# Modulation sums on VectorE, reordered first loads and FFN beginnings in a two-layer flow-matching step

## The chip, the cores and the metric

One core of a Trainium2 chip runs one launch of the kernel. The metric is the device time of the launch in microseconds, lower is better. The other cores are idle.

## The reference

Two layers, each of them an FFN half-step, a mixer and a second FFN half-step, on 640 token columns: 512 latent tokens (group 0) and 128 context tokens (group 1). Each group has its own modulation vectors, nine per layer, of 1024 values:

```python
mod = silu(c) @ w_mod[l] + b_mod[l]          # c or c_ctx; 9 * 1024 values
h = _rmsnorm(x, p["norm_ffn1"]) * (1 + sc1) + sh1
x = x + 0.5 * g1 * _swiglu(h, p["w_ffn1_gate"], p["w_ffn1_up"], p["w_ffn1_down"])
h = _rmsnorm(x, p["norm_mix"]) * (1 + sc2) + sh2
m, ckv_n, krope = _mixer(h, p, tables, ctx_ckv, ctx_krope)
x = x + g2 * m
h = _rmsnorm(x, p["norm_ffn2"]) * (1 + sc3) + sh3
x = x + 0.5 * g3 * _swiglu(h, p["w_ffn2_gate"], p["w_ffn2_up"], p["w_ffn2_down"])
```

`_swiglu` is `(silu(h @ wg) * (h @ wu)) @ wd` with a hidden width of 2816. All is fp32. The mixer (a Fourier part and latent attention) isn't touched by the change.

## The kernel before, in words

**Layout.** Activations stand with features on the 128 partitions: x is 8 tiles of 128x640. A product of fp32 accuracy is made of three products of rounded halves (whi x hi, whi x lo, wlo x hi), so every weight and every activation is split into hi (a ScalarE copy that rounds) and lo (a VectorE subtraction).

**An FFN** (four in all, `ffn_step`, the same name on each engine's program) has 22 pairs of one gate tile and one up tile, in four chunks of 6, 5, 6 and 5 pairs. A chunk is an up phase (its pairs) and a down phase (eight down tiles over the a tiles of the chunk, `down_tiles`, L709). The document calls a chunk's down phase a 6-tile or 5-tile chunk. Gate and up of a pair are made together by seven products of half width, P1 to P7 (`cycle`, L687), in the manner of Strassen and Winograd: on weights (units 0 to 6, some of them sums that GpSimd makes in `weight_sums`, L535), on h and on differences of h (t_hi, t_lo, made in `split_h` and `split_differences`). The order of the products is P1 P2 P6 P5 P7, P1 of the next pair, P4 P3. VectorE adds the banks (c11, u2, u3, c22, c21, c12).

**Loads** all stand in one program of SyncE (`ffn_loads`, L451), which waits and issues in order. Raw buffers are in twos: pairs (1 MB), down tiles (384 or 320 KB, `down_load`, L440) and modulation weights `wm` (512 KB in one or two pieces, `mod_load`, L425). A down tile goes: load, ScalarE's `hi_down` (L1083), VectorE's `lo_down` (L1626), TensorE's `tile` (L723). In VectorE's down loop (L1746) iteration k waits for tile k, updates x with it and makes lo_down of tile k+3.

**Modulation vectors** are made during the FFNs. A vector has 8 loads of 128x1024. A load step (`mod_product`, L611) is four products 128x32 by 128x256 on TensorE with the silu of c as weights. After the eighth ScalarE copies the row (`mod_copy`), TensorE turns it (`mod_turn`) and VectorE adds the bias (`mod_add`). `mod_slots` (L132) deals the loads out, one to a pair or down tile, two to the pairs of the first chunk: 48 loads in the first FFN, 24, 48 and 8 in the others. `mod_load` for load n+2 waits until n is used:

```python
sp.wait_ge(s_wmused, n - 1)
```

**Before the first FFN** two vectors are made from 16 own buffers (`wm_start`), whose 24 loads ScalarE's program issues (L1455), while SyncE loads x and the first two pairs. Then come eight squares for the norm, h with its differences, and the first weights (L1466 to L1479 on ScalarE, L1984 to L2001 on VectorE).

## Time and profile before

| | us |
|---|---|
| runs, median of 3 | 2870.26 (2869.45 to 2870.42) |
| the execution profiled | 2868.66 |
| its span | 2866.8 |
| TensorE busy | 2721.6 (95%) |
| VectorE busy | 1919.2 (67%) |
| ScalarE busy | 1209.0 (42%) |
| GpSimd busy | 635.1 (22%) |
| DMA, mean | 95 GB/s |

The page is read from the busy shares to the waits: an engine at 95% bounds the kernel on the mean, but a stage can have another bound. In the rows PE is TensorE, DVE VectorE, ACT ScalarE, POOL GpSimd, and SPq SyncE's queue of issues. A row of a timeline gives start, length, engine, line, output<-inputs, how many in a row (x2), and in brackets the idle time before it with what ended it. A row of busy time by stretch gives the stretch and its length, for each engine busy us and instructions, then the granted clock of TensorE as a share of full speed (1.00 is 2.4 GHz, 0.50 is 1.2 GHz), the DMA share and GB/s.

### The profile page before, as it was taken

How to read it: one execution, taken by the hardware profiler on the slowest of the kernel's cores; microseconds unless marked ns; L12 is line 12 of the kernel's file. 1: busy time of each engine (PE TensorE's matmuls, PEld its weight loads, DVE VectorE, ACT ScalarE, POOL GpSimd, SP SyncE). 2: the span in 40 equal slices, each digit the busy share in tenths (PEclk: the TensorE clock that was granted, in tenths of full speed). 3: DMA queues.
4: the chain of work that ended last, by engine and by line, in shares of the span. 5: the costliest groups of instructions: out<-in, count | busy, mean ns of one | idle time of the engine just before them, and what ended most of it. 6: DMA issues, size and time to landing. Idle time of an engine off the chain costs nothing. (4 is left out here: it accounts for less than half of the span.)

```text
span 2866.8 us, 44489 instructions
## 1 busy us (share of the span) xinstructions
PE 2721.6 (95%) x18052; PEld 2545.8 (89%) x18052; DVE 1919.2 (67%) x2649; ACT 1209.0 (42%) x1881; POOL 635.1 (22%) x322
## 2 busy tenths in 40 slices
PE   1999999999999999999979999999999998999997
PEld 0989989987799989999979999899778998999997
DVE  4848666775634784876887568487664458866866
ACT  4424333546522442433454334255564235433433
POOL 0413314002200131341322314120220002232330
PEclk7999999999999999999999999999999999999999
DMA  5343432220122334322224443322101222312212
GB/s 203 132 150 123 145 124 85 83 69 22 41 71 66 103 118 151 108 73 74 97 73 160 135 140 129 122 70 68 57 30 51 71 65 103 126 66 81 94 55 74
DMA packets 86444, 273.01 MB, mean 95 GB/s; under 512 B 8736, under 2 KB 10016, under 8 KB 86112
## 3 DMA queue, kind: packets, MB, share of 16 engines
q1 hardware_dynamic: 81760, 260.88, 27.4%
q10 hardware_dynamic: 4480, 9.28, 0.9%
q8 instruction: 144, 2.36, 0.3%
q14 instruction: 60, 0.49, 0.1%
HBM read 267.21 MB, written 2.92 MB: 94 GB/s over the span
## 5 line engine op out<-in xcount | busy, mean ns | idle before, releaser
L548 POOL TENSOR_TENSOR sums_raw<-raw_pairs 128x1024 f32<-128x1024 f32 x88 | 239.1, 2717 | 1718.8 <-DVE weights_lo L1521 1253.1
L576 PE MATMUL ps<-h_hi,weights_hi 128*128 128x322 f32 (+1 forms) x1408 | 444.3, 316 | 41.2 <-DVE h_lo L1521 16.4
L1521 DVE TENSOR_TENSOR weights_lo<-sums_raw,weights_hi 128x1024 fp32r<-128x1024 f32 (+2 forms) x304 | 328.1, 1080 | 220.2 <-ACT weights_hi L1091 166.7
L580 PE MATMUL ps<-h_hi,weights_lo 128*128 128x322 f32 (+1 forms) x1408 | 440.5, 313 | 0.0
L578 PE MATMUL ps<-h_lo,weights_hi 128*128 128x322 f32 (+1 forms) x1408 | 439.7, 312 | 0.0
L576 PE MATMUL ps<-t_hi,weights_hi 128*128 128x322 f32 (+1 forms) x1056 | 334.6, 317 | 1.5 <-DVE weights_lo L1521 1.5
L580 PE MATMUL ps<-t_hi,weights_lo 128*128 128x322 f32 (+1 forms) x1056 | 328.3, 311 | 0.0
L576 PE MATMUL ps<-a_hi,weights_hi 128*128 128x320 f32 x1408 | 327.6, 314 | 0.7 <-DVE weights_lo L1521 0.7
L578 PE MATMUL ps<-t_lo,weights_hi 128*128 128x322 f32 (+1 forms) x1056 | 327.4, 310 | 0.0
L578 PE MATMUL ps<-a_lo,weights_hi 128*128 128x320 f32 x1408 | 322.0, 310 | 0.0
L580 PE MATMUL ps<-a_hi,weights_lo 128*128 128x320 f32 x1408 | 321.8, 309 | 0.0
L576 PEld LDWEIGHTS ps<-h_hi,weights_hi 128*128 128x128 f32 x1408 | 268.0, 190 | 52.1 <-DVE weights_lo L1521 19.1
L580 PEld LDWEIGHTS ps<-h_hi,weights_lo 128*128 128x128 f32 x1408 | 268.8, 191 | 0.0
L578 PEld LDWEIGHTS ps<-h_lo,weights_hi 128*128 128x128 f32 x1408 | 268.5, 191 | 0.0
L576 PEld LDWEIGHTS ps<-a_hi,weights_hi 128*128 128x128 f32 x1408 | 234.3, 189 | 22.0 <-issue 18.9
L1091 ACT ACTIVATE weights_hi<-sums_raw 128x640 fp32r<-128x640 f32 (+1 forms) x128 | 101.0, 789 | 345.9 <-DMA sums_raw<-in_w_down 218.6
L578 PEld LDWEIGHTS ps<-a_lo,weights_hi 128*128 128x128 f32 x1408 | 236.3, 189 | 0.0
L580 PEld LDWEIGHTS ps<-a_hi,weights_lo 128*128 128x128 f32 x1408 | 236.0, 188 | 0.0
L1521 DVE TENSOR_TENSOR weights_lo<-raw_pairs,weights_hi 128x1024 fp32r<-128x1024 f32 (+1 forms) x176 | 232.5, 1323 | 0.0
L1497 DVE TENSOR_TENSOR mix_w_lo<-raw,mix_w_hi 128x1024 fp32r<-128x1024 f32 (+3 forms) x92 | 132.7, 1443 | 137.2 <-ACT mix_w_hi L1027 135.1
L576 PEld LDWEIGHTS ps<-t_hi,weights_hi 128*128 128x128 f32 x1056 | 199.3, 189 | 23.4 <-issue 21.4
L1070 ACT ACTIVATE weights_hi<-sums_raw 128x1024 fp32r<-128x1024 f32 x88 | 93.4, 1061 | 292.3 <-POOL sums_raw L552 198.4
(255 smaller groups left out, 5598.6 us busy)
## 6 DMA issues: line engine op xcount, KB each, us to landing
raw_pairs<-in_w_up SPq DMA_DIRECT2D x88, 1024.0 KB, 5.0
wm<-in_w_mod SPq DMA_DIRECT2D x88, 512.0 KB, 3.7
sums_raw<-in_w_down SPq DMA_DIRECT2D x64, 384.0 KB, 4.1
raw<-in_w_merge SPq DMA_DIRECT2D x32, 704.0 KB, 4.1
wm<-in_w_mod SPq DMA_DIRECT2D x80, 256.0 KB, 2.9
sums_raw<-in_w_down SPq DMA_DIRECT2D x64, 320.0 KB, 3.0
raw<-in_w_in SPq DMA_DIRECT2D x16, 512.0 KB, 3.5
raw<-in_w_out SPq DMA_DIRECT2D x16, 512.0 KB, 3.5
```

The lines of the kernel that those rows point to most:

```text
L548: nc.gpsimd.tensor_tensor(sums_raw[:, UNIT:3 * UNIT].rearrange("p (s c) -> p s c", s=2), w.rearrange("p (s c) -> p s c", s=2)[:, :, 0:UNIT ...
L576: nc.tensor.matmul(out, whi, v, start=first, stop=False)
L578: nc.tensor.matmul(out, whi, v, start=False, stop=False)
L580: mm = nc.tensor.matmul(out, wlo, v, start=False, stop=last)
L1070: nc.scalar.activation(weights_hi[:, 3 * UNIT:5 * UNIT], sums_raw[:, 2 * UNIT:4 * UNIT], ACT.Copy).then_inc(s_his, 1)
L1091: nc.scalar.activation(weights_hi[:, w:w + n * P], down_raw(j, n * P), ACT.Copy).then_inc(s_dhi, 1)
L1497: tt(w_lo[s][:, 0:w], raw[s][:, 0:w], w_hi[s][:, 0:w].bitcast(F32), ALU.subtract).then_inc(s_split, 1)
L1521: return tt(out, whole, hi.bitcast(F32), ALU.subtract)
```

## The change

It has five parts.

1. Nine of the sixteen later vectors are made in down phases, one to a chunk (`MADE` with stage 1: chunks 0 to 2 of the first three FFNs), by VectorE: `mod_part` multiplies a load by the silu of c, a scalar for each partition, and adds it to `mod_acc`, once for each group; its first is a plain multiply. It stands at the head of an iteration of the down loop. In 6-tile chunks all eight loads go this way, in 5-tile chunks six, and loads 6 and 7 stay on TensorE, after tiles 3 and 5. After the last tile `mod_sum` sums over partitions by products with ones in the group's column. `mod_acc` lies in tmp, over sq, std, ga and part of ub, so VectorE waits for `s_modsum` before the next chunk.
2. The other seven vectors are made in up phases on TensorE, two loads in each of the first four pairs of a chunk. The fourth FFN has none. All turns stand in up phases. SyncE's `mod_load` waits for the reader of load n, TensorE (`s_wmused`) or VectorE (`s_wmread`).
3. The first loads: ScalarE issues x and the first two pairs, SyncE the 24 loads of the first vectors. Four squares come before the first vector, four among the splits of h, and weights and the second vector between them.
4. In an FFN's first pair P3 stands third, the norm's sum after P5, and VectorE's reciprocals (`inverse`) behind `lo_s` of the next pair. Up is scaled in one instruction (`up_scaled`) instead of two. The root goes to acc instead of std in FFNs.
5. `split_h` on ScalarE waits for the sums and the lo of the tile before instead of for all lo differences, and GpSimd's sums for an FFN's second pair wait for all differences.

```diff
-MOD_ORDER = [[(0, 1), (0, 0)], [(0, v) for v in range(2, 8)], [(0, 8), (1, 0), (1, 1)],
-             [(1, v) for v in range(2, 8)], [(1, 8)]]
-MODS_BEFORE = [sum(len(part) for part in MOD_ORDER[:n]) for n in range(len(MOD_ORDER) + 1)]
-GATE_MODS = [MODS_BEFORE[f + 1] + 1 for f in range(FFNS)]
-NORM_MODS = [2, 5, 8, MODS_BEFORE[3], MODS_BEFORE[3] + 3, MODS_BEFORE[3] + 6]
+FIRST_VECTORS = [(0, 1), (0, 0)]
+MADE = [(0, 0, 0, 0, 2), (0, 0, 1, 0, 3), (0, 1, 0, 0, 6), (0, 1, 1, 0, 4), (0, 2, 0, 0, 7), (0, 2, 1, 0, 5),
+        (1, 0, 0, 0, 8), (1, 0, 1, 1, 0), (1, 1, 1, 1, 1), (1, 2, 1, 1, 2),
+        (2, 0, 0, 1, 8), (2, 0, 1, 1, 3), (2, 1, 0, 1, 6), (2, 1, 1, 1, 4), (2, 2, 0, 1, 7), (2, 2, 1, 1, 5)]
+VECTORS = FIRST_VECTORS + [(layer, vector) for _, _, _, layer, vector in MADE]
+FIRST_MADE = len(FIRST_VECTORS)
...
+GATE_MODS = [made((f // 2, 8 if f % 2 else 2)) for f in range(FFNS)]
+NORM_MODS = [made(*[(l, v) for v in of]) for l in range(DEPTH) for of in ((0, 1), (3, 4), (5, 6, 7))]
+PAIR_SLOTS = [(2 * n, 2 * n + 1) for n in range(KT // 2)]
+TILE_ORDER = {0: [(k, "DVE", k) for k in range(KT)], 2: [(k, "DVE", k) for k in range(KT)],
+              1: [(0, "DVE", 0), (1, "DVE", 1), (2, "DVE", 2), (6, "PE", 3), (3, "DVE", 3), (4, "DVE", 4), (7, "PE", 5), (5, "DVE", 5)]}
+
+
+def vector_of(f, c, stage):
+
+    for n, (f_of, c_of, stage_of, _, _) in enumerate(MADE):
+        if (f_of, c_of, stage_of) == (f, c, stage):
+            return FIRST_MADE + n
...
+def load_order():
+
+    loads = []
+    for n, (_, c, stage, _, _) in enumerate(MADE):
+        for k, by, slot in (TILE_ORDER[c] if stage else [(k, "PE", k // 2) for k in range(KT)]):
+            loads.append((FIRST_MADE + n, k, by, slot))
+    return loads
+
+
+LOADS = load_order()
+
+
+def load_number(e, k):
+
+    return next(n for n, (e_of, k_of, _, _) in enumerate(LOADS) if (e_of, k_of) == (e, k))
+
+
+def loads_used(n):
+
+    return LOADS[n][2], sum(by == LOADS[n][2] for _, _, by, _ in LOADS[:n + 1])
+
+
+def loads_of(e, by):
+
+    return [(k, slot) for e_of, k, by_of, slot in LOADS if (e_of, by_of) == (e, by)]
+
+
+def sums_made(e):
+
+    return sum(stage for _, _, stage, _, _ in MADE[:e - FIRST_MADE + 1])
...
-        for name, of in ([("P1", pair)] if first else []) + [(name, pair) for name in ("P2", "P6", "P5", "P7")] + \
-                ([] if last else [("P1", pair + 1)]) + [("P4", pair), ("P3", pair)]:
+        early, late = ([("P3", pair)], []) if pair % PAIRS == 0 else ([], [("P3", pair)])
+        for name, of in ([("P1", pair)] if first else []) + [("P2", pair)] + early + \
+                [(name, pair) for name in ("P6", "P5", "P7")] + ([] if last else [("P1", pair + 1)]) + [("P4", pair)] + late:
...
+        mod_acc = [tmp[:, g * D:(g + 1) * D] for g in range(2)]
+        cond_rows = cond[:].rearrange("p k c -> p (k c)")
+        group_ones = [cond_rows[:, 3 * 32 + 16 - g:4 * 32 + 16 - g] for g in range(2)]
...
+            for dst, src in ((bmod, i["b_mod"]), (gains, i["gains"])):
+                sp.dma_start(dst[:], src).then_inc(s_gains, 16)
+
+            def first_mod_load(n):
+                layer, vector = FIRST_VECTORS[n // KT]
+                to = 0
+                for b, col, w in mod_pieces(vector):
+                    sp.dma_start(wm_start[n][:, to:to + w], i["w_mod"][layer, b, n % KT, :, col:col + w]).then_inc(s_start[n], 16)
+                    to += w
+
+            for n in range(2 * KT):
+                if n == KT:
+                    sp.dma_start(lat_gain[:], i["lat_gains"]).then_inc(s_const, 16)
+                    sp.dma_start(rope_tab[NOPE:P, :], i["rope"]).then_inc(s_const, 16)
+                first_mod_load(n)
...
+            def mod_load(n):
+                e, k, _, _ = LOADS[n]
+                f = MADE[e - FIRST_MADE][0]
+                if f % 2 and MADE[LOADS[n - 2][0] - FIRST_MADE][0] < f:
                     sp.wait_ge(s_chunk, (f // 2 + 1) * MIX_CHUNKS + CREDIT)
-                elif m < 2 and f == 0:
+                elif n < 2:
                     sp.wait_ge(s_startused, 2 * KT)
                 else:
-                    sp.wait_ge(s_wmused, n - 1)
-                layer, vector = MOD_ORDER[f + 1][m // KT]
+                    by, count = loads_used(n - 2)
+                    sp.wait_ge(s_wmused if by == "PE" else s_wmread, count)
+                layer, vector = VECTORS[e]
...
+                def mod_loads(c, stage, slot):
+                    for n in of_f:
+                        e, _, _, slot_of = LOADS[n]
+                        if (e, slot_of) == (vector_of(f, c, stage), slot) and n + 2 in of_f:
+                            mod_load(n + 2)
...
+                        mod_loads(c, 0, t - FIRST[c])
                     for j in range(KT):
                         if j + 2 < KT:
                             down_load(f, c, j + 2)
@@ -475,10 +523,7 @@
                             sp.wait_ge(s_lo22, g0 + PAIRS)
                             sp.wait_ge(s_s4, g0 + PAIRS)
                             mixer_load(f // 2, 0, i["w_in"][f // 2, IN_ORDER[0]])
-                        for _ in slots["tile", c, j]:
-                            if ahead < total:
-                                mod_load(f, ahead)
-                            ahead += 1
+                        mod_loads(c, 1, j)
...
+                if t == 1:
+                    pool.wait_ge(s_tlo, (f + 1) * KT // 2)
...
+            def mod_steps(e, slot):
+                mine = loads_of(e, "PE")
+                for k, slot_of in mine:
+                    if slot_of == slot:
+                        n = load_number(e, k)
+                        pe.wait_ge(s_wm[n % 2], mod_landed(n))
+                        mod_product(e, k, wm[n % 2], k == mine[0][0],
+                                    k == mine[-1][0] and len(mine) == KT).then_inc(s_wmused, 1)
+
+            def mod_sum(e):
+                mine = loads_of(e, "PE")
+                if mine:
+                    pe.wait_ge(s_wmused, loads_used(load_number(e, mine[-1][0]))[1])
+                else:
+                    pe.wait_ge(s_modrow, e + START)
+                pe.wait_ge(s_wmread, loads_used(load_number(e, loads_of(e, "DVE")[-1][0]))[1])
+                for g in range(2):
+                    for j in range(4):
+                        mm = nc.tensor.matmul(bank(6)[32 * j:32 * j + 32, 0:MOD_COLS], group_ones[g],
+                                              mod_acc[g][:, j * MOD_COLS:(j + 1) * MOD_COLS],
+                                              start=(g == 0 and not mine), stop=(g == 1))
+                mm.then_inc(s_modsum, 1)
...
+                    def p3():
+                        pe.wait_ge(s_lo34, g + 1)
+                        up_product(g, "P3", HALF, unit(5), first_half(h_hi, 1), first_half(h_lo, 1))
+
                     up_product(g, "P2", ext, unit(1), second_half(h_hi, 1), second_half(h_lo, 1),
                                (lambda i: pe.wait_ge(s_hlo, nn * KT + 2 * i + 2 + START)) if start else None)
                     if start:
-                        norm_sum(nn)
+                        p3()
...
+                    e = vector_of(step, c, 1)
                     for j in range(2, KT):
                         tile(j, range(n))
-                        mods(slots["tile", c, j], turning("tile", c, j))
-
-                turning = mod_turns(slots)
+                        if e:
+                            mod_steps(e, j)
+                    if e:
+                        mod_sum(e)
...
-                act.wait_ge(s_tlo, n * KT // 2 + k // 2)
+                if k < 2:
+                    act.wait_ge(s_tlo, n * KT // 2)
+                else:
+                    act.wait_ge(s_tsum, n * KT // 2 + k // 2)
+                    act.wait_ge(s_hlo, nn * KT + k - 1 + START)
...
+            act.dma_start(x[:], i["x"]).then_inc(s_x, 16)
+            for n in range(2):
+                act.dma_start(raws[n].rearrange("p (s c) -> p s c", s=2),
+                              i["w_up"][0, 0, n].rearrange("s p c -> p s c")).then_inc(s_pair[n], 16)
             act.wait_ge(s_condin, 16)
-            act.wait_ge(s_fill, 6)
+            act.wait_ge(s_fill, 7)
             nc.scalar.activation(cond[:, :, 0:2], cond_in[:], ACT.Silu).then_inc(s_cond, 1)
             nc.scalar.activation(ident_r[:], ident[:], ACT.Copy).then_inc(s_identr, 1)
             act.wait_ge(s_x, 16)
-            for k in range(KT):
+            for k in range(KT // 2):
                 square(0, k)
             mod_copy(0)
+            hi_a(0)
+            hi_22(0)
             act.wait_ge(s_coef, 1)
             for k in range(KT):
                 split_h(0, k)
                 if k % 2:
+                    square(0, KT // 2 + k // 2)
                     split_differences(0, k // 2)
-            hi_a(0)
-            hi_22(0)
-            mod_copy(1)
-            split_shift(0, 0)
-            hi_34(0)
-            hi_s(0)
+                if k == 3:
+                    mod_copy(1)
+                elif k == 4:
+                    split_shift(0, 0)
+                elif k == 5:
+                    hi_34(0)
+                    hi_s(0)
...
+            def mod_part(e, k):
+
+                n, last = load_number(e, k), MADE[e - FIRST_MADE][0] * PAIRS + FIRST[MADE[e - FIRST_MADE][1] + 1] - 1
+                _, count = loads_used(n)
+                dve.wait_ge(s_wm[n % 2], mod_landed(n))
+                if k == 0:
+                    dve.wait_ge(s_alo, last + 1 + START)
+                else:
+                    dve.wait_ge(s_wmread, count - 1)
+                for g in range(2):
+                    if k == 0:
+                        ins = nc.vector.tensor_scalar(mod_acc[g], wm[n % 2][:], cond[:, k, g:g + 1], None, ALU.mult)
+                    else:
+                        ins = stt(out=mod_acc[g], in0=wm[n % 2][:], scalar=cond[:, k, g:g + 1], in1=mod_acc[g],
+                                  op0=ALU.mult, op1=ALU.add)
+                ins.then_inc(s_wmread, 1)
...
-                dve.wait_ge(s_c22, g + 1)
-                tt(ub[:, 0:HALF], ub[:, 0:HALF], rstd[:, 0:HALF], ALU.mult)
 
             def c21(g):
                 dve.wait_ge(s_product, DONE[g, "P4"])
                 tt(ub[:, HALF:TB], bank(up_bank(g, "P4"), 0, TB - HALF), u_sum, ALU.add).then_inc(s_c21, 1)
+
+            def up_scaled(g):
+                dve.wait_ge(s_c22, g + 1)
                 dve.wait_ge(s_c21, g + 1)
-                tt(ub[:, HALF:TB], ub[:, HALF:TB], r_one[:, HALF:TB], ALU.mult).then_inc(s_usc, 1)
+                dve.wait_ge(s_rstd, g // PAIRS // 2 * 3 + g // PAIRS % 2 * 2 + 1)
+                tt(ub, ub, r_one[:], ALU.mult).then_inc(s_usc, 1)
...
+                    if first and c and loads_of(vector_of(step, c - 1, 1), "DVE"):
+                        dve.wait_ge(s_modsum, sums_made(vector_of(step, c - 1, 1)))
...
                     else:
                         lo_s(g + 1)
+                    if g == g0:
+                        inverse(nn)
                     c21(g)
+                    up_scaled(g)
                     if last:
...
+                    summed = dict((slot, k) for k, slot in loads_of(vector_of(step, c, 1), "DVE"))
                     for k in range(KT):
+                        if k in summed:
+                            mod_part(vector_of(step, c, 1), summed[k])
                         dve.wait_ge(s_dused, d0 + k + 1)
                         dve.wait_ge(s_half, step + 1)
                         update(ORDER[k], pair((k + 1) % 3), half_g, 0)
```

## Rows read from the trace of the kernel before

**Rows 1.** Waits of TensorE: who waits for whom, us, times, longest.

```profile
PE ps L634 <- ACT mod_row L1035: 42.0, 7, 22.7
...
PE ps L576 <- DVE h_lo L1521: 16.4, 5, 7.3
```

**Rows 2.** Busy time by stretch, instructions on a_hi: the six 6-tile chunks, sum.

```profile
160.73:210.24 49.51, 38.04 (x192) 30.05 (x192) 0.83 (x1) 0.74 (x1) 1.00 0.37 124
...
1317.80:1360.04 42.24, 35.98 (x192) 29.99 (x192) 0.82 (x1) 0.74 (x1) 1.00 0.19 57
...
sum 302.39, PE 228.07 PEld 182.00 DVE 4.95 ACT 4.43; mean PE 38.01 PEld 30.33 DVE 0.83 ACT 0.74
```

**Rows 3.** Busy time by stretch: the three 5-tile chunks and their sum.

```profile
276.48:317.98 41.50, 41.50 (x308) 36.68 (x307) 16.52 (x30) 8.55 (x14) 4.97 (x3) 1.00 0.41 135
1207.19:1242.39 35.20, 35.20 (x243) 35.20 (x241) 15.93 (x28) 7.86 (x12) 4.98 (x3) 1.00 0.19 55
...
sum 118.21, PE 118.21 PEld 108.56 DVE 48.98 ACT 24.96 POOL 14.92; mean PE 39.40 PEld 36.19 DVE 16.33 ACT 8.32 POOL 4.97
```

**Rows 4.** SyncE's issues in the first 6-tile chunk: start, length, issue.

```profile
171.58 0.43 SPq L449 DMA_DIRECT2D sums_raw<-in_w_down  x1
...
178.90 0.80 SPq L437 DMA_DIRECT2D wm<-in_w_mod  x2
179.75 0.43 SPq L449 DMA_DIRECT2D sums_raw<-in_w_down  x1
```

**Rows 5.** ScalarE in that chunk: start, length, instruction, idle time before it.

```profile
175.73 0.85 ACT L1091 ACTIVATE weights_hi<-sums_raw 128x768 fp32r<-128x768 f32 x1 [9.04 <-DMA sums_raw<-in_w_down]
...
184.15 0.84 ACT L1091 ACTIVATE weights_hi<-sums_raw 128x768 fp32r<-128x768 f32 x1 [4.03 <-DMA sums_raw<-in_w_down]
```

**Rows 6.** VectorE in that chunk.

```profile
166.79 0.83 DVE L1521 TENSOR_TENSOR a_lo<-tmp,a_hi 128x640 fp32r<-128x640 f32 x1 [0.88 <-ACT a_hi L1168]
...
198.56 0.96 DVE L1521 TENSOR_TENSOR weights_lo<-sums_raw,weights_hi 128x768 fp32r<-128x768 f32 x1 [5.83 <-ACT weights_hi L1091]
...
199.58 1.00 DVE L1604 SCALAR_TENSOR_TENSOR x<-ps,half_g,x 128x512 f32<-128x512 f32 x2
205.90 1.23 DVE L1521 TENSOR_TENSOR weights_lo<-sums_raw,weights_hi 128x1024 fp32r<-128x1024 f32 x1 [5.32 <-ACT weights_hi L1080]
```

**Rows 7.** SyncE's issue in the first 5-tile chunk.

```profile
292.38 0.43 SPq L449 DMA_DIRECT2D sums_raw<-in_w_down  x1
```

**Rows 8.** ScalarE in that chunk.

```profile
296.45 0.74 ACT L1091 ACTIVATE weights_hi<-sums_raw 128x640 fp32r<-128x640 f32 x1 [2.19 <-DMA sums_raw<-in_w_down]
```

**Rows 9.** Groups of VectorE by shape: busy us, mean ns, idle before.

```profile
L1521 DVE TENSOR_TENSOR weights_lo<-sums_raw,weights_hi 128x1024 fp32r<-128x1024 f32 x176 | 214.4, 1219 | 53.5 <-ACT weights_hi L1080 49.9
```

**Rows 10.** Busy time by stretch after a stop of 5.29 us: granted clock.

```profile
414.00:416.00 2.00, 2.00 (x11) 0.86 (x12) 1.55 (x3) 0.00 (x0) 0.00 (x0) 0.50 0.00 0
418.00:420.00 2.00, 2.00 (x10) 2.00 (x9) 0.00 (x0) 0.00 (x0) 0.00 (x0) 0.59 0.85 282
```

**Rows 11.** Load steps (tile wm) in up phases of first chunks, first and fourth FFN.

```profile
77.33:160.73 83.40, 6.57 (x96) 2.53 (x96) 0.98 0.44 148
2411.70:2492.40 80.70, 4.28 (x64) 1.67 (x64) 0.99 0.35 115
```

**Rows 12.** ScalarE before the first FFN.

```profile
38.56 0.36 ACT L1035 ACTIVATE mod_row<-ps 128x256 f32<-128x256 f32 x1
40.35 1.01 ACT L1131 ACTIVATE tmp<-x,scale_a 128x512 f32<-128x512 f32 x2 [1.43 <-DVE scale_a L1575]
...
47.29 1.01 ACT L1131 ACTIVATE tmp<-x,scale_a 128x512 f32<-128x512 f32 x2 [1.70 <-DVE h_lo L1521]
```

**Rows 13.** TensorE, the first product.

```profile
71.22 0.61 PE L576 MATMUL ps<-h_hi,weights_hi 128*128 128x322 f32 x1 [2.35 <-DVE t_lo L1521]
```

**Rows 14.** Busy time by stretch: DMA share and GB/s of the first loads.

```profile
5.00:37.00 32.00, 5.63 (x64) 2.92 (x64) 4.95 (x6) 6.71 (x10) 4.86 (x3) 1.00 1.01 386
```

**Rows 15.** VectorE at the second FFN's beginning.

```profile
998.94 2.65 DVE L1524 SCALAR_TENSOR_TENSOR tmp<-tmp 128x320 f32<-128x320 f32 x1 [0.18 <-ACT tmp L1131]
```

193 lines of the change are left out of this document (80 added, 113 removed).

## The prediction

> **What bounds the kernel now.** Read the waits of TensorE first [rows 1]. Its largest waits are for a modulation row that ScalarE copies (42.0 us, mostly in the first 70 us) and for the halves of h at the beginnings of the FFNs (16.4 us). Nearly everywhere else TensorE is the bound, so there work taken from it is a gain, and whatever stalls it is a loss at full price. Next come the stretches by stage, one for each group of eight down tiles: the reader is to see that six chunks (6 tiles of a each; five with modulation loads, one without) last 302.4 us together and that the one without lasts 42.24 [rows 2], and that the three 5-tile chunks last 118.2 with the loadless one at 35.20 [rows 3]. Then the queue of the loads in one such stretch [rows 4], what ScalarE does when a load lands [rows 5] and what VectorE does after it [rows 6]. These last three views decide the case.
>
> **What leaves TensorE.** There are 16 vectors of 8 load steps after the first two. Before, 72 of the 128 steps stand in up phases, 56 in down phases. Four further steps in a first chunk make 83.40 out of 80.70 us [rows 11], 0.68 each; I take 0.65. After, the up phases hold 56 steps (7 vectors), 16 fewer, -10.4 us, and seven turns of a row more, taken at 0.45 (at most 41.50 - 35.20 - 8 x 0.65 = 1.1 by the chunk that has one, [rows 3]), +3.2. Up phases: -7.2. Nothing hides these, so it is full gain. In the down phases 66 loads go to VectorE, six stay, and a product with ones for both groups comes, two steps' work, 1.3 us. If nothing else happened a 6-tile chunk would last 42.24 + 1.3 and a 5-tile chunk 35.20 + 1.3 + 1.3.
>
> **What the down phases get instead.** This is the main term. SyncE's queue issues in order. In iteration j of a down phase it issues the load of down tile j+2 and then `mod_load(n+2)`, which waits until load n of slot j has been read. Before, TensorE read it after down tile j, two tiles before tile j+3 was needed. After, VectorE reads it in `mod_part`, and in VectorE's own order `mod_part` of slot j stands behind `lo_down(j+2)`. So: down load j+3 is queued behind a modulation load that waits for mod_part(j); lo_down(j+3) waits for that down load; mod_part(j+1) stands behind lo_down(j+3). It is a ring of one load in flight, and TensorE waits for lo_down at every tile. The ring's length in a 6-tile chunk, step by step:
> mod_part: two instructions over 128x1024, by the nearest two-input form 1.219 us each [rows 9], 2.5 with the hand-over. The multiply-adds of an update, 512 and 128 columns, take 1.00 together [rows 6], which points to the same size. SyncE wakes and issues one modulation load: 0.4, the distance in the queue before of the pair of issues without a gap (the two-piece form takes 0.85, from 178.90 to 179.75, [rows 4]). From issue to the start of the ScalarE copy: 171.58 to 175.73 is 4.15, 179.75 to 184.15 is 4.40 [rows 4, 5], both behind a modulation load as here. I take 4.15. Copy 0.87 [rows 5], lo_down 0.96 [rows 6]. Sum 8.9 us a tile. TensorE's own tile is 42.24/8 = 5.28 [rows 2].
> Count from the start of the chunk. a_lo ends at 6.9 (166.79 + 0.83 - 160.73, [rows 2, 6]), half_g 0.1, mod_part(0) ends at 9.5. Tile 3 is ready at 9.5 + 6.4 = 15.9, where TensorE needs it (it also had it there before). Tile 7 is ready four rounds later, at 51.5. Then VectorE still has parts 5, 6 and 7. Behind part 5 and its update stands lo_34 of the next pair, which waits for GpSimd's sums and ScalarE: before, it ended 205.90 + 1.23 - 199.52 = 7.6 us after the last lo_down [rows 6], so at 59.1. Part 6, an update of 1.0 and part 7 make 65.1. TensorE's product with ones waits for that though tile 7 ended at 56.8, and ends at 66.4. In those 8 us the clock falls: after the 5.3 us stop before 414 the granted clock was 0.50 and still 0.59 at 418 to 420 [rows 10], so about 5.6 us at half rate, 2.8 lost. A 6-tile chunk lasts 69.2. Six of them, 415.2 against 302.4 [rows 2]: +112.8.
> A 5-tile chunk: the vectors there (4 and 1) are in two pieces, so 0.85 to issue; load to copy 296.45 - 292.38 = 4.07 [rows 7, 8]; copy 0.74, lo_down 0.82 (0.96 scaled). Ring 2.5 + 6.6 = 9.1. Tile 3 at 16.0, tile 7 at 52.4, its end at 56.8 (35.20/8 = 4.4), product 1.3, and lo_s of the next pair, behind lo_34 and two updates, comes 1.4 too late for the third product: 59.5. The two loads left to TensorE don't break the ring, since slots 0 to 4 hold a VectorE part each. Three chunks 178.5 against 118.2 [rows 3]: +60.3.
> Down phases together +173.1. Ends for it: with parts at 2.0, landings of 3.4 and no fall of the clock the ring is 7.6 and the sum about +95. With landings of 5 and parts stretched by GpSimd it is about 10.3 and the sum about +220. I keep the rows' values, because each part of the ring but the sums themselves stands in the trace.
>
> A sentence of the Trainium skill speaks to the part the trace lacks. The page "VectorE: DVE Perf Modes" (Mode 2×_2P) states that a tensor_scalar between SBUF operands runs two results a cycle even in fp32, because it has one tensor input, and a two-tensor operation cannot. No large tensor_scalar is in this trace. By that rule only the first part of each vector (a plain multiply) would be half as long, an estimate of 1.2 us off nine chunks, 11 us in all, and the ring would stay as it is.
>
> **Start.** Before, ScalarE issues the vectors' loads and makes all eight squares, and copies the row at 38.56 [rows 12]; four rounds of h follow, one per 6.9 us, 1.70 of it idle (40.35 to 47.29, [rows 12]), and TensorE begins at 71.22 [rows 13]. After, x goes first, and the DMA engines move 386 GB/s [rows 14]: x, two pairs and the first vector are 2.6 + 2.1 + 4.2 MB, so landed at about 28. The row is copied at 29 and the rounds begin at 31. Without the idle time, with a square in it, a round is about 5.6; with the two weight copies 25.5 for all four, done at 56.5, when P1, P2 (24 products at 42.24/288 = 0.147, twice that at half clock, 7.0) and P3 (1.8) are already behind. That is like a start at 48. The inverse out of the way of the next pair's weights adds 1 or 2. I take -24, ends -10 (loads shared worse, VectorE the limit) and -32.
>
> **FFN beginnings.** At 998.94 a 320-column operation took 2.65 us beside GpSimd's sums [rows 15], where 640 columns of an update take 1.00 [rows 6], and the sums' other two instructions meet the two behind it; GpSimd now waits for the differences, an estimated 4 us off the wait of 7.3 [rows 1]. P3 fills 1.8 of the wait for differences, and the reciprocals no longer stand before the next pair's weights, about 2. I take 7.5 at two beginnings and 5 at the third (there the sums of the first pair collide, which isn't changed): -20, ends -5 and -30. The new waits in the FFN cycle (inverse behind lo_s, one scaling instead of two) hold only the end of a pair, behind a whole pair of TensorE work; their cover is gone only if the end is over 3 us late: between 0 and +5, taken as 0.
>
> **Sum.** Against the execution profiled (2868.66, of which 2866.8 is span; the median of the runs is 2870.26, 1.6 above, and I leave that out): 2868.7 + 173.1 - 7.2 - 24 - 20 = 2990.6, so 2990 us, 4% slower.
>
> **Rivals.**
> A, faster: the ring doesn't close, because loads run far enough ahead, and VectorE's 4.4 us a tile fit in 5.28. For it: VectorE is idle most of a down phase (5.83 us before one lo_down, [rows 6]; ScalarE's share of it in [rows 5]). Against it: the order of the queue in the code, and two raw buffers. Chunks of 43.6 and 37.8 give 261.6 and 113.4 in place of 302.4 and 118.2: -45.6, so 2868.7 - 45.6 - 7.2 - 44 = 2772. The ring decides as soon as one round exceeds a tile, at a landing above 0.5 us; all in [rows 4 to 8] are over 4. Chance 0.06.
> B, VectorE itself is the bound, not the ring: 4.4 us against 4.4 in 5-tile chunks, and parts 6 and 7 late behind lo_34. That costs about 5 at each of nine chunks on top of A: 2817. Chance 0.03.
> C, worse: the stops of 3.6 us between tiles also drop the clock. At half rate a tile is 9.6 us, longer than the ring, so each of the nine chunks gets about 3 to 5 longer: 3025. For it: the clock fell after 5.3 us of idle time [rows 10]; against it: here the stops are shorter. Chance 0.14.
> D, mine with its bounds: 2990. Chance 0.77.
>
> **How the numbers follow.** D and C are slower than before, A and B faster. The range takes D's terms without their worst ends together (down phases +120 to +205) and C's middle: 2935 to 3035. About 0.2% (6 us) is what can be told from no change; nothing I see ends there but a compromise of A and D, 0.01. Slower 0.90, faster 0.09.
>
> **What would show it.** Right: in a 6-tile down phase the modulation and down issues stand about 9 us apart, lo_down rows too, each behind a ScalarE wait for the down load of some 4 us or more; TensorE stops 3 to 4 us before tiles 4 to 7 and about 8 before the product with ones; the six chunks last near 69 us. TensorE's first product at 43 to 48 instead of 71. No row of 2.65 at the second FFN's beginning. Wrong: if the down issues run ahead of the parts, if a chunk lasts under 50 us, or if a part takes much under 2.5 us; if the first product doesn't come before 60, the start's term fails.

## Result: 5.5% slower, as forecast in its main term

The changed kernel takes 3027.64 us (median of 4 runs, 3025.03 to 3029.15), the kernel before 2869.86 in the runs beside it (2867.55 to 2870.42). The ratio is 1.055, with a 95% interval of 1.053 to 1.057. The forecast was 2990, range 2935 to 3035. The profiled executions have spans of 3025.8 and 2866.8 us, so the loss to be explained is 159.0 us. The time lies 37 us above the forecast, 7 us inside the upper end of the range.

The waits of TensorE, after (who waits for whom, us, times, longest). They answer to [rows 1]:

```profile
PE ps L624 <- DVE weights_lo L1601: 101.0, 43, 5.4
PE ps L690 <- DVE tmp L1664: 53.3, 6, 9.6
...
PE ps L624 <- DVE tmp L1771: 16.5, 4, 5.0
PE ps L624 <- DVE h_lo L1601: 13.3, 6, 5.1
```

The first row is waits for rests (lo halves) of weights, 99.2 of its 101.0 us at down tiles; the second is for VectorE's sum at the end of a down phase. The second is new, and the first cost far less before:

```profile
PE ps L576 <- DVE weights_lo L1521: 14.7, 10, 2.4
```

The third row above is new too and stands in the second pair of an FFN. The long waits for a modulation row are gone.

Busy time by stretch, after, for the nine chunks with sums (length, busy time of each engine with its instructions, granted clock, DMA share, GB/s). They answer to [rows 2, 3]:

```profile
139.94:208.39 68.45, 48.41 (x306) 45.91 (x305) 39.40 (x47) 10.13 (x14) 6.71 (x3) 0.89 0.28 91
277.57:339.14 61.57, 43.78 (x274) 40.54 (x273) 31.76 (x41) 9.75 (x15) 6.71 (x3) 0.92 0.30 99
...
1950.11:2017.87 67.76, 49.90 (x307) 47.41 (x305) 39.30 (x46) 10.13 (x14) 6.72 (x3) 0.88 0.24 81
sum 595.03, PE 430.30 PEld 405.86 DVE 331.25 ACT 90.15 POOL 60.42; mean PE 47.81 PEld 45.10 DVE 36.81 ACT 10.02 POOL 6.71
```

Before, the same nine lasted 302.39 + 118.21 [rows 2, 3]: the down phases cost 174.4 us. VectorE, which got the new work, is busy 39.4 of 68.45 us. It is not full; it waits too. Where, the first chunk shows. SyncE's issues after, which answer to [rows 4]:

```profile
157.53 0.33 SPq L481 DMA_DIRECT2D wm<-in_w_mod  x1
157.91 0.89 SPq L493 DMA_DIRECT2D sums_raw<-in_w_down  x1
166.96 0.33 SPq L481 DMA_DIRECT2D wm<-in_w_mod  x1
167.33 0.43 SPq L493 DMA_DIRECT2D sums_raw<-in_w_down  x1
```

VectorE there, answering to [rows 6]:

```profile
147.31 1.42 DVE L1662 TENSOR_SCALAR tmp<-wm,cond 128x1024 f32<-128x1024 f32 x2
...
163.58 0.96 DVE L1601 TENSOR_TENSOR weights_lo<-sums_raw,weights_hi 128x768 fp32r<-128x768 f32 x1 [5.15 <-ACT weights_hi L1162]
164.46 2.47 DVE L1664 SCALAR_TENSOR_TENSOR tmp<-wm,cond,tmp 128x1024 f32<-128x1024 f32 x2
166.85 1.00 DVE L1702 SCALAR_TENSOR_TENSOR x<-ps,half_g,x 128x512 f32<-128x512 f32 x2
172.36 0.96 DVE L1601 TENSOR_TENSOR weights_lo<-sums_raw,weights_hi 128x768 fp32r<-128x768 f32 x1 [4.51 <-ACT weights_hi L1162]
```

ScalarE there, answering to [rows 5], and TensorE:

```profile
171.49 0.84 ACT L1162 ACTIVATE weights_hi<-sums_raw 128x768 fp32r<-128x768 f32 x1 [7.94 <-DMA sums_raw<-in_w_down]
```

```profile
164.59 0.56 PE L624 MATMUL ps<-a_hi,weights_hi 128*128 128x320 f32 x2 [3.36 <-DVE weights_lo L1601]
...
206.53 1.94 PE L690 MATMUL ps<-tmp,cond 128*32 128x256 f32 x16 [9.60 <-DVE tmp L1664]
```

Read them as one round. The sum starts at 164.46 and ends at 166.93; the modulation load is issued at 166.96, the down load behind it at 167.33, its copy starts at 171.49 (4.16 later), the rest at 172.36, the next sum at 173.24. This round lasts 8.78 us, the shortest of the chunk's four; by the starts of the rests (154.16, 163.58, 172.36, 181.47, 190.36) the others last 9.42, 9.11 and 8.89. Each engine is idle while one of the others works.

TensorE shows a second effect. Its stops before tiles 4 to 7 are 3.36, 1.70, 3.56 and 1.81 us, not alike. The two tiles behind a long stop and behind a short one, by stretch:

```profile
164.59:171.68 7.09, 7.08 (x36) 6.82 (x36) 3.26 (x4) 0.19 (x1) 0.00 (x0) 0.76 0.38 129
173.38:178.93 5.55, 5.54 (x36) 5.28 (x36) 3.25 (x4) 0.00 (x0) 0.00 (x0) 1.00 0.37 108
```

Behind the long stop the granted clock falls and the tile lasts 7.09 us in place of 5.55. That takes time from the next stop and not from the round, since 7.09 is still shorter than the round. Only where nothing waits for the ring any more, at the end of a chunk, does the slower clock cost time (see the 5-tile chunks below).

### The profile page after: what moved, and what is told of

The parts are those of the page before. It is cut to its first block and busy times, and to the rows that moved or that the text cites. A ratio compares the mean times of both kernels' runs of the same rounds, so it can differ in the third digit from the quotient of the medians.

```text
span 3025.8 us, 44060 instructions
## 1 busy us (share of the span) xinstructions
PE 2757.1 (91%) x17668; PEld 2592.7 (86%) x17668; DVE 2064.9 (68%) x2693; ACT 1206.1 (40%) x1881; POOL 644.0 (21%) x323
## 5 line engine op out<-in xcount | busy, mean ns | idle before, releaser
L596 POOL TENSOR_TENSOR sums_raw<-raw_pairs 128x1024 f32<-128x1024 f32 x88 | 245.3, 2787 | 1865.2 <-DVE weights_lo L1601 1339.7
L1601 DVE TENSOR_TENSOR weights_lo<-sums_raw,weights_hi 128x1024 fp32r<-128x1024 f32 (+2 forms) x304 | 337.3, 1110 | 273.6 <-ACT weights_hi L1162 236.1
L624 PE MATMUL ps<-h_hi,weights_hi 128*128 128x322 f32 (+1 forms) x1408 | 455.7, 324 | 51.4 <-DVE tmp L1771 16.5
L624 PE MATMUL ps<-a_hi,weights_hi 128*128 128x320 f32 x1408 | 342.6, 326 | 99.2 <-DVE weights_lo L1601 99.2
L624 PEld LDWEIGHTS ps<-a_hi,weights_hi 128*128 128x128 f32 x1408 | 248.6, 200 | 111.4 <-DVE weights_lo L1601 111.1
L626 PE MATMUL ps<-a_lo,weights_hi 128*128 128x320 f32 x1408 | 336.9, 322 | 0.0
L628 PE MATMUL ps<-a_hi,weights_lo 128*128 128x320 f32 x1408 | 335.2, 320 | 0.0
L626 PEld LDWEIGHTS ps<-a_lo,weights_hi 128*128 128x128 f32 x1408 | 250.6, 200 | 0.0
L628 PEld LDWEIGHTS ps<-a_hi,weights_lo 128*128 128x128 f32 x1408 | 249.3, 199 | 0.0
L626 PEld LDWEIGHTS ps<-t_lo,weights_hi 128*128 128x128 f32 x1056 | 200.7, 190 | 0.0
```

Source lines behind the costliest of these rows:

```text
L596: nc.gpsimd.tensor_tensor(sums_raw[:, UNIT:3 * UNIT].rearrange("p (s c) -> p s c", s=2), w.rearrange("p (s c) -> p s c", s=2)[:, :, 0:UNIT ...
L624: nc.tensor.matmul(out, whi, v, start=first, stop=False)
L626: nc.tensor.matmul(out, whi, v, start=False, stop=False)
L628: mm = nc.tensor.matmul(out, wlo, v, start=False, stop=last)
L1601: return tt(out, whole, hi.bitcast(F32), ALU.subtract)
```

## Experiments

"Plain" below is the changed kernel, 3027.64 us. All times are medians; a ratio is to the kernel before on the same chip. Runs 5 to 8 and run 11 used other chips than the rest, so between those only the ratios tell a difference of a few us.

**1. Down loads ahead of modulation loads.** One move in SyncE's order (a cut of the edit, as in all runs below); VectorE's work stays.

```
-                        mod_loads(c, 1, j)
+                        if j >= 2:
+                            mod_loads(c, 1, j - 2)
+                        if j == KT - 1:
+                            mod_loads(c, 1, KT - 2)
+                            mod_loads(c, 1, KT - 1)
```

> In a down phase each modulation load is issued two tiles later in SyncE's order, so that a down load stands ahead of it and no longer waits for VectorE's sum of two tiles before; nothing else changes. My theory (the ring: load, copy, rest, product, sum, and then SyncE, which issues the next down load only behind the modulation load): the copies come about 5.5 us apart in place of 9, a 6-tile chunk falls from 68 to 44 to 51 us and a 5-tile chunk from 62 to 39 to 43, VectorE becoming the next limit; the whole time is 2802 to 2860, likeliest 2825. Rival 1 (VectorE itself is the limit, with its sum of 2.5 us, its product rest and its update in each tile): the phases lose less than a quarter of what they gained, and the time stays above 2950. Rival 2 (the transfers share the memory and simply arrive late): the load to landing of a down tile stays at 3.0 to 4.2 us and TensorE waits for it as before, above 2990.

Measured: 2807.9 us, ratio 0.979 (0.978 to 0.980). 220 us faster than plain, and 2% faster than the kernel before. The nine chunks:

```profile
140.98:185.73 44.75, 43.41 (x307) 42.64 (x305) 38.11 (x46) 10.27 (x14) 6.75 (x3) 1.00 0.44 135
254.21:292.92 38.71, 38.07 (x275) 35.90 (x273) 30.93 (x41) 9.59 (x15) 6.69 (x3) 1.00 0.51 158
...
sum 386.83, PE 374.57 PEld 363.51 DVE 321.01 ACT 90.85 POOL 60.51; mean PE 41.62 PEld 40.39 DVE 35.67 ACT 10.09 POOL 6.72
```

Almost the same VectorE work (321 against 331 us busy) now fits, and 208.2 of the 216.3 us of span come back inside these chunks. So the loss was the order of waits in one queue, not the work. VectorE as the bound is refuted for the 6-tile chunks; the 5-tile chunks end 0.6 to 2.1 us late on its updates.

**2. Sums back on TensorE.** The loads' order stays as in the plain kernel.

```
+TILE_ORDER = {c: [(k, "PE", k) for k in range(KT)] for c in range(3)}
...
                         tile(j, [n - 1])
+                        if e:
+                            mod_steps(e, j)
```

> All modulation products of the down phases back on TensorE, two loads ahead and with SyncE's order as it is in the changed kernel; VectorE makes no sums. Theory: TensorE releases a modulation buffer with its own product behind the tile, so the ring is short and the stops of 1.7 to 3.6 us a tile and the 8 to 9.6 us before the sum's product go; TensorE gets eight products of about 0.85 us more per chunk. A 6-tile chunk comes to 46 to 53 us, a 5-tile chunk to 38 to 44, the total to 2825 to 2880, likeliest 2845. Rival 1 (the excess is in SyncE's order alone, whichever engine multiplies): chunks stay above 60 and the time above 2960. Rival 2 (the other parts of the change, P3 third and the start, carry the loss): above 2990.

Measured: 2840.0, ratio 0.990 (0.988 to 0.991). 6-tile chunks last 48.3 to 48.8 us and 5-tile chunks 41.4 to 42.5. The same queue order costs nothing when the reader of the modulation buffer is TensorE: it reads behind its own tile, two tiles before the blocked load is needed. Order and reader together make the ring. Beside run 1 it also prices the sums: with the ring open, having them on VectorE is worth 32 us.

**3. The bank of P3 added early.** TensorE waits 3.84 us for the row `tmp L1771` at the second pair; VectorE adds that bank only there.

```
                         if not first:
-                            c12(g - 1)
+                            if g != g0 + 1:
+                                c12(g - 1)
...
                     u2_p5(g)
+                    if g == g0:
+                        c12(g)
```

> In an FFN's first pair VectorE adds the first pair's P3 bank (which is now done third) right behind its P5 sum, and not at the beginning of the second pair; down phases as in the changed kernel. Theory: P2 of the second pair waits 3.83 us at each of the four FFN beginnings for this bank; the waits go, with 0 to 1 us of clock each: 3005 to 3013, likeliest 3010. Rival (the reciprocals, 4.2 us behind it on VectorE, then delay the next bank or the next weights' rests by as much): within 5 us of 3027, with a wait of 3 to 4 us for another VectorE row in the same 15 us.

Measured: 3031.8, ratio 1.057 (1.055 to 1.058): no gain over plain. The theory failed and the rival held. Stops of TensorE in the second FFN's second pair, plain and then this kernel:

```profile
1060.77 0.64 PE L624 MATMUL ps<-h_hi,weights_hi 128*128 128x322 f32 x1 [3.84 <-DVE tmp L1771]
```

```profile
1063.27 0.41 PE L624 MATMUL ps<-h_hi,weights_hi 128*128 128x320 f32 x1 [0.80 <-DVE weights_lo L1601]
1068.73 0.64 PE L624 MATMUL ps<-h_hi,weights_hi 128*128 128x322 f32 x1 [3.42 <-DVE weights_lo L1601]
```

3.84 us became 0.80 + 3.42 = 4.22, on other rows. Taking one wait away only showed the next: here VectorE's sequence itself is late.

**4. Runs 1 and 3 together.**

> The edits of the two runs with down loads ahead of the modulation loads and with the early bank addition, together. If both theories hold and the two do not touch each other, the time is that of the first minus 14 to 22 us: 2785 to 2840, likeliest 2808, below the kernel before (2870) and the changed one. If VectorE has become the limit in the down phases the early addition still gives its 14 to 22 us, since it stands in the up phases. If the order on VectorE at the FFN beginning only moves the wait, it equals the first run within 5 us.

Measured: 2810.6, ratio 0.979 (0.978 to 0.981), run 1 within the uncertainty. The early addition has no effect there either, as the last of the three cases has it.

**5. One tile of distance instead of two.** As run 1, with `mod_loads(c, 1, j - 1)` and one load left over at the end.

> The changed kernel with the modulation loads of the down phases issued one tile later instead of two. Theory of the ring: the down load of tile j+3 now waits for the sum of tile j-1 rather than j, so the ring of 8.9 us spans two tiles, 4.5 us a tile, less than the 5.3 us that TensorE needs for a 6-tile product: the ring is open and the time is that of the two-tile version, 2804 to 2814; only the 5-tile chunks, 4.4 us of TensorE a tile, may keep 0 to 2 us each. Rival (what helped was the greater distance of the two kinds of transfer, in memory or queue, and not the order of the waits): half of the gain, 2880 to 2950.

Measured: 2833.7, ratio 0.987 (0.985 to 0.989). In all six 6-tile chunks the tiles run for 42.4 us without a stop, so the ring is open in them with one tile, as the sum of links says. But the total is 26 us above run 1, outside the forecast. What was missed is the end of the chunk: the last sums run later, and TensorE stops before the product that adds them. That row and the first 2 us of the next phase, in this kernel and then in run 1:

```profile
184.36 1.24 PE L693 MATMUL ps<-tmp,cond 128*32 128x256 f32 x16 [2.68 <-DVE tmp L1667]
...
185.53:187.60 2.07, 2.07 (x11) 2.07 (x9) 1.34 (x2) 0.38 (x1) 1.20 (x1) 0.50 0.58 224
```

```profile
184.72 1.07 PE L694 MATMUL ps<-tmp,cond 128*32 128x256 f32 x16 [1.34 <-DVE tmp L1668]
...
185.73:187.70 1.97, 1.97 (x17) 1.97 (x14) 1.50 (x2) 0.38 (x1) 0.94 (x1) 1.00 0.72 245
```

The last number but two is the granted clock. After a stop of 2.68 us the next phase begins at half clock and lasts 69.79 in place of 68.48 us; after 1.34 it begins at full clock. So a stop that is 1.34 longer costs 2.6. The stops before the six products are 2.2 to 3.6 us in this kernel; these chunks with the phases behind them are 17.7 us longer than in run 1, and the 5-tile chunks with theirs, where the waits for an update grew from 4.0 to 7.7 us together, 7.5. Together that is the whole difference of the spans, 25.1.

**6. Half of the sums in the closed ring.** Plain order; the second group's sum (the context tokens') is left out for all loads but the first, so this kernel's output is not the reference's. In the text on record a group is called a sample.

```
-                for g in range(2):
+                for g in range(2 if k == 0 else 1):
```

> The changed kernel with its order of loads, the ring closed; of the two scalar-tensor-tensor operations that VectorE makes for tiles 1 to 7 of a sum only the first sample's is left, so the second sample's modulation keeps only its first product and the output is another. Theory: the sum's 2.47 us is one link of a closed ring, so each tile shortens by 1.23 us, 7 tiles in each of six 6-tile chunks and 5 in each of three 5-tile chunks: 6 x 7 x 1.23 = 52 plus 3 x 5 x 1.23 = 18, 70 in all, and 0 to 15 of clock: 2942 to 2960, likeliest 2952. Rival 1 (load and landing set the pace, VectorE's sum lies beside them): within 15 us of 3028. Rival 2 (VectorE falls below a threshold and the phases become TensorE-bound): below 2900.

Measured: 2962.7, ratio 1.032 (1.031 to 1.034), 65 us less than plain where the links say 70 less, and 3 above the range. The nine chunks sum to 530.88 us, 64.2 less. VectorE is idle for more than half of them (244.1 us busy), so what counts is that the sum is a link.

**7. P3 back in last place.** On top of run 1: `early, late = [], [("P3", pair)]`, and on TensorE `p3()` behind P4 in every pair.

> Down loads ahead of modulation loads as in the first run (2807.9), and P3 back in last place in an FFN's first pair; the norm's sum stays behind P5. The early addition of P3's bank moved the wait of 3.84 us at the second pair to waits of 0.80 and 3.43 us for weights' rests, so theory A is that VectorE's own sequence (norm, rests, reciprocals of 4.2 us, the silu's table load before the product) bounds an FFN's first 35 us and that P3's place is worth 0 to 3 us at each of four beginnings: 2805 to 2820, likeliest 2812. Theory B (P3 third fills a stop on TensorE that VectorE's queue does not give back): 2820 or more. Theory C (P3 third costs, through the bank that it takes from the second pair's P2): 2800 or less, with no stop of over 3 us in the second pair.

Measured: 2806.4, ratio 0.978 (0.976 to 0.979), no different from run 1. Theory A holds on its low side. In the first FFN the stop of 3.84 us for P3's bank (74.53 in run 1) goes, and one of 2.71 us for a rest of weights stands 6 us later (80.34). P3's place is worth nothing that can be told here.

**8. The next weights ahead of the silu.** On top of run 4, in an FFN's second pair:

```
                         lo_34(g)
+                        if g == g0 + 1:
+                            lo_a(g + 1)
                         gated(g - 1)
...
+                        if g == g0 + 1:
+                            hi_a(g + 1)
                         silu_of(g - 1)
```

> Down loads ahead, early addition of P3's bank (2810.6 together), and in an FFN's second pair ScalarE's copy and VectorE's rest of the next pair's first weights moved ahead of the silu and of the product that waits for it. Theory A: the wait of 3.43 us for that rest at each of the four beginnings goes, the 0.80 us stays, and the next is at most 1 us: 2793 to 2802, likeliest 2797. Rival (a sequence of VectorE's work is displaced, not shortened: the product, the next bank addition and the copy of silu are late by 1 to 2 us in its place): 2803 to 2812, with the wait for another VectorE row.

Measured: 2805.4, ratio 0.977 (0.976 to 0.979); against run 4 (2810.6) 5 us by the medians, intervals that touch. In the first FFN the stop of 3.42 us at 81.33 goes and one of 2.01 appears at 94.49, one pair later, again for a rest of weights. Mostly the rival: displaced, not shortened.

**9. The product of the sums behind P1 of the next chunk**, on top of run 8: `mod_sum` is called after `p1(g0 + tiles[0])`.

> Down loads ahead, early addition of P3's bank, the next pair's first weights ahead of the silu (2805.4 together), and the eight products that add VectorE's sum moved on TensorE from the end of a down phase behind P1 of the next chunk. Theory A: the stop of 1.34 us ahead of them in six chunks goes, since P1's 3.3 us of TensorE cover it, and in three 5-tile chunks nothing is lost: 6 x 1.34 = 8, so 2794 to 2800, likeliest 2797. Rival (the row copy on ScalarE, which stands ahead of the copy of P1 and now starts 4 us later, and VectorE's first addition of the chunk, which waits for the same products, become late): a stop of 1 to 3 us before P2' or P6 of the next pair at seven places, 2803 to 2820.

Measured: 2801.9, ratio 0.976 (0.975 to 0.978), the fastest kernel of this study, though not told apart from run 8 with certainty. It lies between the two forecast ranges. The six stops of 1.34 go, and the 6-tile chunks with the phases behind them are 8.4 us shorter than in run 8, as theory A has it. But the waits for an update behind the three 5-tile chunks grow from 0.45, 1.70 and 2.18 to 1.60, 2.47 and 3.14, and these chunks with their phases are 6.5 us longer, where theory A had nothing.

**10. GpSimd not held.** On top of run 1, this leaves out:

```
-                if t == 1:
-                    pool.wait_ge(s_tlo, (f + 1) * KT // 2)
```

> Down loads ahead of modulation loads (2807.9), and GpSimd's sums for an FFN's second pair no longer held until the norm's differences are done. Theory A (shared access: GpSimd's work stretches VectorE's, as the rows of 0.48 and 1.55 us for the same operation in the two kernels suggest): the stop of TensorE for h_lo in the first pair of three FFNs grows from 2.96 to 6 or 7.3 us and part of it, 1 to 2 us, returns at the second pair since VectorE's later work is freed: 2811 to 2822, likeliest 2816. Rival (the stretched rows came from other neighbours, or the later waits give it all back): 2805 to 2810.

Measured: 2823.3, ratio 0.984 (0.983 to 0.986), 15 us slower than run 1 and just above the range. At the second FFN's beginning, GpSimd and VectorE in this kernel, then VectorE in run 1, where GpSimd starts only after it:

```profile
970.09 2.35 POOL L598 TENSOR_TENSOR sums_raw<-raw_pairs 128x1024 f32<-128x1024 f32 x1 [10.47 <-DVE weights_lo L1603]
```

```profile
970.13 2.66 DVE L1606 SCALAR_TENSOR_TENSOR tmp<-tmp 128x320 f32<-128x320 f32 x1 [0.17 <-ACT tmp L1208]
972.71 1.54 DVE L1621 TENSOR_TENSOR tmp<-tmp 128x320 f32<-128x320 f32 x1
974.18 1.54 DVE L1606 SCALAR_TENSOR_TENSOR tmp<-tmp 128x320 f32<-128x320 f32 x1
```

```profile
966.39 0.49 DVE L1608 SCALAR_TENSOR_TENSOR tmp<-tmp 128x320 f32<-128x320 f32 x1 [0.18 <-ACT tmp L1210]
966.80 0.48 DVE L1623 TENSOR_TENSOR tmp<-tmp 128x320 f32<-128x320 f32 x1
967.20 0.48 DVE L1608 SCALAR_TENSOR_TENSOR tmp<-tmp 128x320 f32<-128x320 f32 x1
```

Three operations of 0.48 us take 5.74 together, each a little longer than the GpSimd instruction beside it (2.35, 1.39 and 1.39 us), and TensorE's stop for h_lo grows from 2.96 to 7.25 us, its value before the change. The page "SBUF — State Buffer" of the Trainium skill (section "SBUF: two separate sides") says that a VectorE operation with two SBUF inputs and a GpSimd one that reads SBUF exclude each other for a whole instruction; the trace agrees, 2.66 us beside 2.35.

**11. First loads as before**, on top of run 1: x and two pairs on SyncE's queue, the sixteen first vector loads on ScalarE's, which is then busy issuing until 25.1 us.

> Down loads ahead of modulation loads (2807.9), and the first loads as in the kernel before: x, the constants and the first two pairs on SyncE's queue, the sixteen first modulation loads on ScalarE's. The order of the computing stays that of the changed kernel (four squares ahead of the row, the others between the rounds of h). Theory A (ScalarE is held by issuing loads until 24.9 us, as its row of 16.83 us in the trace before shows, then makes four squares in 1.63 us each, so it copies the row at about 33.5 in place of 28.5; the rounds of h follow as they do now): first product at 48 to 51 in place of 45.0, 2811 to 2814, likeliest 2812.5; of the start's gain the loads are then 4 to 5 us and the rest is the order of the computing. Rival 1 (the order of the landings counts: the vector's loads last behind x and the pairs): the row at 36 to 39 and 2816 to 2820. Rival 2 (the loads' order gives nothing, the engines' order everything): within 2 us of 2808.

Measured: 2813.9, ratio 0.981 (0.980 to 0.982), 6 us above run 1, with intervals of the ratios that touch. The row is copied at 32.27 instead of 28.52 and the first product stands at 48.66 instead of 45.02, which is theory A. The loads' order is worth these 3.6 us of the start (6 by the medians). The rest is the order of computing: with the old order of the loads the first product still stands 22.6 us before the 71.22 of the kernel before.

## Why the prediction was right, and where it missed

**The ring: right.** Forecast 8.9 us a tile, measured 8.8 to 9.4 in the first chunk; 6-tile chunks forecast at 69.2 each, measured 67.8 to 69.2; 5-tile at 59.5, measured 61.3 to 62.5; together +173.1 against +174.4. Run 1 shows the cause and run 6 the size of one link. That the two totals agree within 1.3 us is in part luck: the 6-tile chunks gave +107.3 (forecast +112.8) and the 5-tile chunks +67.1 (forecast +60.3).

The 2 us more of a 5-tile chunk stand at its end. Tile 7 starts 50.9 to 52.1 us after the start of the chunk, no later than the forecast 52.4, although TensorE's own two modulation products also wait (1.00 and 1.06 us in the first of these chunks): the ring covers them. But the stop before tile 7 is 3.3 to 5.4 us, the granted clock behind it is 0.76, 0.64 and 0.70, and tile 7 with the last product takes 7.2 to 8.4 us, where I had 5.7. The wait for an update after it is 2.0 to 3.1 us, where I had 1.4. So rival C's mechanism, a clock that falls behind the stops, is there. The ring hides it in all tiles but the last, so it costs far less than C has it. A tile behind a stop of 3.4 us lasted 7.1 us, not C's 9.6 (which is also not twice 5.28, as half rate for the whole tile would be).

The first part of a sum, the plain multiply, takes 1.42 us where two sums take 2.47, as the sentence cited from the Trainium skill (page "VectorE: DVE Perf Modes", Mode 2×_2P) has it; it stands ahead of the ring and changes little.

**The tail: the place right, its parts off both ways.** I had the stop before the last product at 8 us; it is 6.8 to 9.6, and 9.60 in the first chunk. The step that was too short there is the time from the last down rest to the end of lo_34: taken over from the kernel before as 7.6 us, it is 9.4 (191.32 to 200.69), since GpSimd's sums, which lo_34 waits for, now run beside a sum of VectorE. GpSimd in the first chunk, before and after:

```profile
199.66 2.39 POOL L548 TENSOR_TENSOR sums_raw<-raw_pairs 128x1024 f32<-128x1024 f32 x1 [54.71 <-DVE weights_lo L1521]
```

```profile
191.47 3.30 POOL L596 TENSOR_TENSOR sums_raw<-raw_pairs 128x1024 f32<-128x1024 f32 x1 [64.86 <-DVE weights_lo L1601]
```

GpSimd is busy 6.71 us in this chunk against 4.96 before. The clock loss behind the stop, which I had at 2.8 us inside the chunk, comes in the next phase instead, at 0.9 us each (5.4 us for six, below). Without it the forecast for a chunk was 66.4 and not 69.2, against the 67.8 to 69.2 measured; one error covers the other.

**Up phases: right in the steps, one cost left out.** The twelve up phases other than an FFN's first, before, after and in run 1:

```profile
sum 822.33, PE 821.64 PEld 800.77 DVE 724.79 ACT 403.12 POOL 344.95; mean PE 68.47 PEld 66.73 DVE 60.40 ACT 33.59 POOL 28.75
```

```profile
sum 837.52, PE 836.05 PEld 813.28 DVE 705.64 ACT 391.96 POOL 336.13; mean PE 69.67 PEld 67.77 DVE 58.80 ACT 32.66 POOL 28.01
```

```profile
sum 829.15, PE 827.53 PEld 804.63 DVE 712.60 ACT 392.37 POOL 338.19; mean PE 68.96 PEld 67.05 DVE 59.38 ACT 32.70 POOL 28.18
```

Run 1 has the same steps and turns as plain and no long stops: 8.4 of the +15.2 are what it saves, the slow beginnings of phases. Of these 5.4 stand behind the six 6-tile chunks (granted clock 0.50 to 0.67 in the first 2 us) and 3.0 behind the first and the third 5-tile chunk, where TensorE waits 3.14 and 2.61 us for an update (0.66 and 0.78). The first phases of FFNs 2 to 4 hold 16 steps fewer, an estimated 10.9 us by the 0.68 of [rows 11]. With the 4 of the first FFN (2.7) the up-phase term is 15.2 - 13.6 = +1.6 against -7.2 forecast, and -6.8 without the aftermath.

**Start: near.** The first product moved from 71.22 to 44.64, where I had 43 to 48. But the phase behind it grew from 89.51 to 95.30 with four steps fewer: it now overtakes the halves of h (a stop of 5.14) and meets the 3.84 of the second pair. Net 26.6 - 5.8 - 2.7 = 18 us gained, forecast 24.

**FFN beginnings: the step that failed.** I wrote "-20, ends -5 and -30", and took the new waits in the FFN cycle at 0. First phases of FFNs 2, 3 and 4 went from 98.26, 94.52 and 94.41 to 93.36, 92.23 and 89.47, 12.1 us; of these 10.9 are the 16 steps that left. About 1 us is left of 20. The GpSimd hold works (the stop for h_lo fell from 7.25 to 2.96 at two beginnings, and run 10 prices it at 15 us in all), but a new wait of 3.8 to 5.0 us stands at each second pair. All stops of TensorE in the first 40 us were 10.6, 6.1 and 11.0 us at these three beginnings and are 7.1, 6.6 and 8.3. I had said that the inverse behind lo_s was covered by a whole pair of TensorE work. It isn't. VectorE at the second FFN's beginning, after:

```profile
1053.16 1.22 DVE L1601 TENSOR_TENSOR weights_lo<-sums_raw,weights_hi 128x1024 fp32r<-128x1024 f32 x1
1054.29 4.16 DVE L1696 RECIPROCAL r_one<-tmp 128x320 f32<-128x320 f32 x2
...
1060.23 0.48 DVE L1771 TENSOR_TENSOR tmp<-ps,tmp 128x320 f32<-128x320 f32 x1
```

The reciprocals (4.16 us) now stand ahead of the first pair's last bank additions (c21, c12) and of two rests, and VectorE works without a gap from 1052.22 to 1062.96. TensorE's product at 1060.77 waits for the last of these rows. Runs 3, 7 and 8 show that VectorE's sequence is the limit: whichever row is taken out, a stop of 2.0 to 3.4 us appears at a later one. That the reciprocals' place makes it late is read from the trace; no run puts them back.

**The sum.** 174.4 (chunks) + 1.6 (up phases) - 18.1 (start) - 1.2 (beginnings) + 2.6 (the first mixer, 444.33 against 441.69 us) = 159.3, against 159.0 of span. I forecast +122: the missing 37 are beginnings 19, up phases 9, start 6, mixer 2.6, chunks 1. The mixer's 2.6 is a fall of the clock, 73 us into the first mixer, before and after:

```profile
626.00:630.00 4.00, 3.15 (x14) 2.55 (x14) 3.42 (x5) 3.53 (x6) 0.00 (x0) 1.00 0.35 123
```

```profile
664.00:668.00 4.00, 3.09 (x8) 2.48 (x8) 3.50 (x5) 3.46 (x5) 0.00 (x0) 0.51 0.29 96
```

TensorE stops there for 1.9 and 0.9 us in both kernels. The second mixer of the kernel before has the same stops, also falls (0.58), and lasts 444.72 us. Why the first one there stayed at full clock is open.

Rival A named 2772 for an open ring; run 1 opened it, and its profiled execution took 2811.3, 39 above: 17 at the beginnings, 12 in the chunks, 7 at the start, 3 in the mixers. Rival C named 3025, within 3 us of the measured time, but not for C's reason: the chunks came out at +174.4, as in mine, and the missing 37 us stand almost all outside them. That the time lies in the range owes something to luck, since C's middle had set its upper end.

## What to carry to other kernels

Before work moves to another engine, write down who releases the buffer it reads, and what is queued behind the load that waits for that release: one in-order queue joins loops that have nothing to do with each other. If a load can block, issue first whatever is needed sooner. Where a run of small stops sits at one place, find the engine whose order makes them before removing one. Price a stop ahead of a matmul phase together with the slow beginning that can follow it (2.6 us for 1.34 us more of a stop in run 5).

## Not expected of the hardware

- A stop of 2.68 us (with a short product of 1.24 behind it) was enough for a half-clock beginning of the next phase; one of 1.34 was not (run 5 against run 1). Two stops of 1.9 and 0.9 us in the mixer were enough in one execution of the same rows and not in the other (0.51 and 1.00).
- A VectorE operation of 0.48 us took 2.66 beside a GpSimd one of 2.35 (run 10). In the down phases both sides pay: a sum of 2.47 us took 4.59 to 4.62 beside GpSimd, and GpSimd's first instruction took 3.30 us in place of 2.39.
- Issuing 24 loads held ScalarE for 24.05 us in run 11, until 25.1, and for 23.84 us before the change: a queue on a computing engine isn't free. (The row of 16.83 us that the text on record of run 11 names is the part of it behind 7.94 us.)
